# Moving the first block's weight split of the output projection from the last to the first decode sequence

**Trace summary.** How to read it: one execution, slowest core, us unless ns; L and a number is a source line. 1 busy time by engine, 2 the same in 40 slices (tenths; PEclk the granted TensorE clock), 3 DMA queues, 4 the chain that set the end, 5 groups by cost and what they waited for, 6 DMA issues and landing times.

```text
span 1263.0 us, 26095 instructions
## 1 busy us (share of the span) xinstructions
PE 1223.0 (97%) x8624; PEld 1127.6 (89%) x8624; DVE 727.3 (58%) x1322; ACT 527.1 (42%) x1377; POOL 435.8 (35%) x632
## 2 busy tenths in 40 slices
PE   5999999998999999999999999999989999999998
PEld 5999995767989999999999999767779999999998
DVE  5445646664556666666363474656546666665652
ACT  4221324534545555563242122453445555555520
POOL 1014035441544544541010320554325454544400
PEclk9999999999999999999999999999999999999999
DMA  9331104102362232220733130220035533322021
GB/s 315 111 107 54 54 1 107 51 1 76 103 215 77 83 83 76 77 58 1 256 111 128 54 107 1 73 85 1 13 103 159 153 85 84 82 75 74 21 70 51
DMA packets 127905, 108.41 MB, mean 86 GB/s; under 512 B 45681, under 2 KB 123634, under 8 KB 127794
## 3 DMA queue, kind: packets, MB, share of 16 engines
q1 hardware_dynamic: 127794, 107.08, 28.4%
HBM read 96.12 MB, written 10.91 MB: 85 GB/s over the span
## 4 chain that ended last, share of the span: by engine, by line
PE 70%; issue 10%; SPq 9%; DVE 3%; POOL 2%; ACT 1%; POOLq 1%; DVEq 1%; DMA 1%; ACTq 0%
PE ps L978 22%; PE ps L563 7%; PE ps L564 7%; PE ps L565 7%; PE ps L955 3%; PE ps L649 3%; SPq L493 3%; SPq L477 3%; SPq L491 2%; PE ps L1007 2%; PE ps L573 2%; PE ps L574 2%; POOL rstat L2167 1%; PE ps L987 1%; PE ps L805 1%
## 5 line engine op out<-in xcount | busy, mean ns | idle before, releaser
L2001 DVE TENSOR_REDUCE kss<-ksq 128x8 f32<-128x1024 f32 x128 | 155.9, 1218 | 177.5 <-ACT ksq L1487 177.5
L563 PE MATMUL ps<-w_hi,hT_hi 128*128 128x408 f32 (+2 forms) x704 | 242.6, 345 | 0.0
L1487 ACT ACTIVATE ksq<-ps 128x544 f32<-128x544 f32 x256 | 159.9, 625 | 196.5 <-PE ps L978 196.2
L564 PE MATMUL ps<-w_lo,hT_hi 128*128 128x408 f32 (+2 forms) x704 | 239.8, 341 | 0.0
L565 PE MATMUL ps<-w_hi,hT_lo 128*128 128x408 f32 (+2 forms) x704 | 239.1, 340 | 0.0
L978 PE MATMUL ps<-wq_hi,cT_hi 128*128 128x272 f32 x1024 | 224.7, 301 | 0.0
L2337 POOL TENSOR_TENSOR krs<-kss_t,cst 128x8 f32<-128x8 f32 x128 | 209.5, 1637 | 19.0 <-issue 2.6
L978 PE MATMUL ps<-wq_hi,cT_lo 128*128 128x272 f32 x1024 | 212.8, 289 | 0.0
L978 PE MATMUL ps<-wq_lo,cT_hi 128*128 128x272 f32 x1024 | 212.6, 289 | 0.0
L978 PEld LDWEIGHTS ps<-wq_hi,cT_lo 128*128 128x128 f32 x1024 | 161.7, 190 | 0.0
L978 PEld LDWEIGHTS ps<-wq_lo,cT_hi 128*128 128x128 f32 x1024 | 161.7, 189 | 0.0
(11 more groups left out here) (202 smaller groups left out, 1998.1 us busy)
## 6 DMA issues: line engine op xcount, KB each, us to landing
ckv<-in_cache_ckv SPq DMA_DIRECT2D x256, 128.0 KB, 2.0
raw<-in_w_in SPq DMA_DIRECT2D x64, 408.0 KB, 4.3
kp<-in_cache_kpe SPq DMA_DIRECT2D x256, 32.0 KB, 1.8
S<-in_state_ret SPq DMA_DIRECT2D x8, 512.0 KB, 6.1
out<-S SPq DMA_DIRECT2D x8, 512.0 KB, 3.2
wout<-in_w_out SPq DMA_DIRECT2D x8, 344.0 KB, 9.8
z<-in_w_out SPq DMA_DIRECT2D x8, 340.0 KB, 9.8
raw<-in_w_out SPq DMA_DIRECT2D x8, 340.0 KB, 4.3
```

Of the source, the lines that this page charges most:

```text
L563: pe.matmul(out, a_hi, b_hi, start=first, stop=False)
L564: pe.matmul(out, a_hi, b_lo, start=False, stop=False)
L1487: act.activation(ksq[:, q % 2, j, :].rearrange("p (s c) -> p s c", s=2), ps[:, 1 + 2 * j:3 + 2 * j, 0:CUT], ACT.Square).then_inc(kk_sq, 1)
L2001: dve.tensor_reduce(kss[:, hs, 2 * k:2 * k + 2, :], ksq[:, q % 2, :, c0:c0 + HW].rearrange("p j (h k) -> p j h k", h=H), AX.X, ALU.add).th ...
```

**Starting point.**

- median of 3 runs: 1264.19 us (1261.82 to 1264.92)
- the profiled execution: 1264.92 us, its span 1263.0 us
- PE busy: 1223.0 us (97%)
- DVE, ACT, POOL busy: 727.3 (58%), 527.1 (42%), 435.8 us (35%)
- decode sequences, layer 0: about 305 to 578 us of the span
- decode sequences, layer 1: about 924 to 1196 us of the span

**Computes.**

```python
o_a = attend(qn, qp, c, kpe, p).reshape(b, t, MLA_WIDTH) * jax.nn.silu(g_a)
y = jnp.concatenate([o_r, o_a], axis=-1) @ p['w_out']     # (tokens, 1024) @ (1024, 1024)
return x + y, c, kpe, s_new.astype(x.dtype)
```

**Modification.** The four pieces of `split_out(0, ...)` leave the last sequence, where they stood at pairs 0, 2, 3 and 5, and go into the first sequence, at pairs 4, 5, 6 and 7. This is done on both engines, at the same place in each one's list of a pair: on ACT behind `square_pair`, on DVE ahead of `sum_pair`. The transfers and all waits stay as they are.

```diff
-    W0_AT_PAIR = (0, 2, 3, 5)
...
 # scalar engine, and the same edit on the vector engine
-                    if last and q in W0_AT_PAIR:
-                        split_out(0, (W0_AT_PAIR.index(q),))
+                    if first and q >= 4:
+                        split_out(0, (q - 4,))
```

**Effect.** Run time went up by 5.4%.

The changed kernel takes 1332.08 us (median of 4, 1331.55 to 1333.04), the kernel before 1263.52 us (median of 4 runs, 1261.82 to 1264.92). The ratio is 1.0544, with a 95% interval of 1.0526 to 1.0562. The forecast was 1333.3 us in a range of 1326 to 1341.

A forecast was written before the change was run, and what follows sets the result against it. PE was taken to set the pace, busy 268.02 of 273 us. Stall and restart, clock and pieces less what is given back made +34.5 and +34.6 us a layer, +69.1 together: 1333.3 us forecast, range 1326 to 1341.

The forecast's parts named there:

- The condition that decides: First sequence, ACT's piece 0: the new place comes 36.3 us (layer 0) and 34.0 us (layer 1) before wout0 lands.
- The landings: wout0 lands at 363.3 and 981.6 us as before, at most 2 us earlier or 1 us later.
- The restart: Landing to pair 6's first square: 0.82 + 0.79 + 2.14 + 3.11 = 6.86 us; that square +37.8 and +35.5 us.
- The clock: PE restarts at 1.2 GHz after the long wait: 1.5 us a layer, ends 0 and 3.0.
- Rival C: Slower restart: PE stays at 1.2 GHz for three more pairs, +4.5 and +1.7 us a layer, 1346 us; 8 in 100.
- Pieces 1 to 3: First sequence, pairs 5 to 7 behind the restart: 0.2 us a piece, 0.7 a layer, ends 0 and 2.4.
- Rival A: wout0 already landed; pieces cost 0.8 us a layer or nothing, last sequence gives 1.9: 1260.4 to 1262 us; 2 in 100.
- Given back in the second sequence: PE's wait for the third sequence's pages goes: 3.6 us back in layer 0, 1.2 in layer 1.
- Given back in the last sequence: Last sequence loses the pieces and PE's wait for the division: 1.9 us a layer back, ends 1.2 and 2.4.
- The sum: All terms: +34.5 us in layer 0, +34.6 in layer 1, together +69.1 us on the span.

The follow-up runs named there:

- the wait alone: Kernel before with only ACT's wait for wout0 added behind the squares of pair 4 of the first sequence, no piece moved: 1327.48 us, ratio 1.0498.
- the run in which the clock was kept up: Changed kernel plus 276 needless matmuls on PE ahead of its turn of pair 7 in the first sequence: 1331.33 us, ratio 1.0534.
- the early transfers: Changed kernel with the four wout0 transfers moved on SP's list ahead of the second sequence's pages: 1261.78 us, ratio 0.9981.
- The repeated traces: Second executions, on another chip, of the unchanged kernel before (1266.92 us) and of it with only the wout0 transfers issued earlier (1264.35 us).
- the transfers alone: Kernel before with the four wout0 transfers earlier on SP's list, pieces left in the last sequence: 1264.10 us, ratio 0.9993.

**Why the prediction was right, and where it was off.**

- **The condition that decides.** The prediction read it from two rows: ACT's arrival at 327.04 us and the landing at 363.3 us. That was right, and the wait alone shows it to be the cause (1327.5 us with no piece moved).
- **The landings.** Taken over as 363.3 and 981.6 us, within 2 us earlier or 1 us later. Counted from the first square of the layer that is 53.4 and 51.1 us; measured were 51.8 and 52.6. Layer 0 was 1.6 us early. Layer 1 was 1.5 us late, which is outside the stated bound of 1 us. The errors cancelled, and that was luck.
- **The restart.** The chain of 0.82 + 0.79 + 2.14 = 3.75 us to pair 6's low part measured 3.74 and 3.73. The 3.11 us from there came out exactly in layer 0 of the run in which the clock was kept up. That the order on DVE belongs to this chain is shown by the run with the low part behind the sum.
- **The clock.** Forecast 1.5 us a layer, with ends of 0 and 3.0. Measured in layer 1: 1.37 (4.48 us from the low part at 1019.59 to the square, less 3.11). In layer 0 it was 1.78 up to the square of pair 6 and 0.79 more up to that of pair 7, 2.57 in all: this term was too small by 1.1 us. The kept-up clock confirms it, with 3.11 and 3.73 us in these two steps. Rival C had more pairs at the low level. "TensorE: Matmul & The Clock Gate" of the Trainium skill, section "HAM oscillation — how this bites in real kernels", tells of a kernel in which every tile behind a wait for a transfer starts at the low clock. This trace has one such start a layer, behind the one long wait, and full clock before the end of that pair.
- **Pieces 1 to 3.** Forecast 0.7 us a layer. Behind the square of pair 6 the changed kernel loses another 1.33 us in layer 0 (69.17 - 29.90 less the 37.94 at pair 6) and 0.54 in layer 1. But 0.79 of layer 0's is the clock, between pairs 6 and 7. What is left is 0.54 in each layer, all of it at piece 3 (4.20 us from pair 7 to the next pair 0, not 3.66), and it is gone with DVE's low part behind the sum. The sum of the term was nearly right, its spread over three pieces was not.
- **Not seen: what the pieces cost where nothing is waited for.** Rival A priced a piece at 0.2 us or nothing. With the early transfers, four pieces made the first sequence 2.4 us longer in layer 1, which had no wait for the transfer at all, 0.6 a piece. Of these 2.4 us, 1.54 fall between pairs 5 and 6 (953.13 - 947.85, less 3.74), behind piece 0 and half scores. The 1261.8 us of that run lie in the rival's 1260.4 to 1262, but by luck: its second sequences gave back 4.7 us, which the rival does not count, and with these its prices lead to some 1256 to 1257. The price came from ACT's idle stretches; it should have come from DVE, which stands in its half of the piece ahead of its sum.
- **Given back in the second sequence.** Forecast 3.6 and 1.2 us, measured 3.55 and 1.17. The reason given for it held too: all kernels with the long wait behind pair 4 have second sequences of 33.3 to 33.4 us in both layers. But the size was read from one execution of the kernel before. The repeated traces show that it varies (0 to 6.5 us), so that against another execution the forecast could have been some us off.
- **Given back in the last sequence.** Forecast 1.9 us a layer, measured 2.16 and 2.14.
- **The sum.** +69.1 us forecast for the span, +68.2 measured. By layer it was +34.5 and +34.6 forecast, and +33.6 and +35.6 measured in the decode part. The mechanism was right in each layer; that the total is within 1 us is partly luck, as an early landing stands against a late one, and in layer 0 against the clock.

**What to carry to other kernels.**

Before work is moved to an earlier place where an engine is idle, find the row in which its data land and the row in which the engine gets to the new place; if the landing is later, the difference is lost on every engine that waits behind, and with it a restart (3.7 us of another engine's queued work and 1.4 to 2.6 us of clock here). The same move pays a little once the transfer is moved as well: 1261.8 us, and 1258.4 with DVE's half of a piece behind its sum, against 1264.1 with the transfers alone. So the fault was in a landing later than the new place, not in the new place itself. And put an instruction that waits for another engine behind the work which is already there to be done, not ahead of it (5.1 us in the changed kernel).

**What the runs showed of the hardware that was not expected.**

The granted clock doesn't follow the length of a wait alone. In the kernel before, PE waited 1.90 us and ran at 0.50 after it. In layer 0 of the run with the transfers earlier it waited 2.35 us and was granted 0.51 in the stretch behind it. In the run with PE kept busy it waited 3.24 us and ran on at 1.00 (rows above). What PE had done ahead of these waits differs, and these runs don't settle which part of that counts.

The kernel before waited 1.90 us for pages in layer 0 in one execution and 3.59 in another, and its second sequence of layer 1 lasted 34.49 and 33.32 us. A term of this size in one trace is a sample, not a constant. The second trace is from another chip, but on one chip alone 19 executions of this kernel beside the first experiments ranged from 1261.02 to 1269.45 us.
